# Softplus pass of stick-breaking attention: a run of folds is cut at the block that closes a part of the sums

**Profiler page.** The page is one execution under the profiler, slowest core; times in us unless marked ns, Lnnn a source line. Parts: engine busy times, 40 slices in busy tenths (PEclk is TensorE's granted clock), DMA queues, the critical chain, the costliest instruction groups (busy, mean ns, idle before and its releaser), DMA issues.

```text
span 1285.7 us, 23756 instructions; the slowest of 8 cores (1279.9 to 1285.7 us)
## 1 busy us (share of the span) xinstructions
PE 1198.1 (93%) x7812; PEld 503.5 (39%) x7812; DVE 723.0 (56%) x1195; ACT 821.5 (64%) x984; POOL 121.9 (9%) x201
## 2 busy tenths in 40 slices
PE   3799999998999999999999999999899799999997
PEld 1444445433343333344333344333234244444443
DVE  2449885565766676577567657656611333232266
ACT  4626772888988888888889888888854112112132
POOL 2300010001000101000000000000021021100023
PEclk9999999999999999999999999999899899999999
DMA  9755549304121323132222221141049445451634
GB/s 237 156 88 94 87 98 211 61 31 90 57 57 51 78 69 55 54 74 54 54 65 66 49 76 58 41 83 57 19 114 239 40 40 58 38 80 17 227 137 161
DMA packets 134822, 110.05 MB, mean 86 GB/s; under 512 B 85936, under 2 KB 115248, under 8 KB 134704
## 3 DMA queue, kind: packets, MB, share of 16 engines
q1 hardware_dynamic: 69920, 84.04, 21.0%
q0 software_dynamic: 64784, 24.48, 17.8%
HBM read 103.94 MB, written 28.44 MB: 103 GB/s over the span
## 4 chain that ended last, share of the span: by engine, by line
PE 76%; ACT 12%; issue 7%; DMA 3%; DVE 1%; POOL 1%; ACTq 0%; DVEq 0%; POOLq 0%; SPq 0%
PE ps L841 11%; PE ps L977 9%; PE ps L860 8%; PE ps L709 7%; PE ps L659 6%; PE ps L705 5%; PE ps L969 5%; PE ps L992 4%; PE ps L911 4%; ACT wtb L1131 4%; PE ps L962 4%; ACT spt L1131 3%; PE ps L673 3%; PE ps L942 3%; PE ps L882 3%
## 5 line engine op out<-in xcount | busy, mean ns | idle before, releaser
L1131 ACT ACTIVATE wtb<-ps 128x1024 bf16<-128x1024 f32 (+2 forms) x320 | 273.7, 895 | 67.1 <-PE ps L841 56.6
L1131 ACT ACTIVATE spt<-ps 128x1024 bf16<-128x1024 f32 (+2 forms) x320 | 274.1, 896 | 32.9 <-PE ps L841 25.7
L841 PE MATMUL ps<-qT,kT 64*128 64x512 bf16 (+3 forms) x1280 | 215.4, 354 | 21.7 <-ACT spt L1131 10.5
L860 PE MATMUL ps<-spt,cb 128*128 128x512 bf16 (+3 forms) x640 | 173.0, 352 | 4.7 <-ACT wtb L1131 3.5
L1158 ACT ACTIVATE gs<-ps,bgate 128x512 f32<-128x512 f32 x64 | 43.9, 687 | 184.8 <-PE ps L977 184.7
L709 PE MATMUL ps<-hT,wst 128*128 128x512 bf16 x512 | 147.4, 382 | 0.0
L1498 DVE TENSOR_TENSOR tt<-ps,gs 128x512 f32<-128x512 f32 x64 | 44.2, 692 | 176.5 <-ACT gs L1158 176.5
L841 PEld LDWEIGHTS ps<-qT,kT 64*128 64x128 bf16 x1280 | 63.1, 93 | 191.6 <-issue 182.6
L977 PE MATMUL ps<-hT,wst 128*128 128x512 bf16 x512 | 117.0, 382 | 0.0
L911 PE MATMUL ps<-wtb,vtok 128*64 128x512 bf16 (+3 forms) x640 | 90.1, 359 | 0.6 <-ACT wtb L1131 0.5
L1256 DVE SCALAR_TENSOR_TENSOR acc<-xraw,convw,acc 128x2048 f32<-128x2048 f32 x36 | 84.6, 2349 | 5.0 <-ACT acc L1034 2.5
(11 more groups left out here) (146 smaller groups left out, 1491.0 us busy)
## 6 DMA issues: line engine op xcount, KB each, us to landing
seg<-cs_rows SPq DMA_DIRECT2D x32, 512.0 KB, 3.8
wst<-w_in POOLq DMA_DIRECT2D x32, 256.0 KB, 5.9
wst<-w_in POOLq DMA_DIRECT2D x5, 1024.0 KB, 12.9
region<-x SPq DMA_DIRECT2D x8, 512.0 KB, 13.2
xmore<-x SPq DMA_DIRECT2D x8, 512.0 KB, 14.0
sz_rows<-zst SPq DMA_DIRECT2D x32, 128.0 KB, 4.2
xs_rows<-xst SPq DMA_DIRECT2D x16, 256.0 KB, 3.2
xsc<-xs_rows SPq DMA_DIRECT2D x16, 256.0 KB, 2.8
```

Of the source, the lines that this page charges most:

```text
L841: ins = e.matmul(ps[b0 + a_][:, q0:512], lhsT=kT[par][pr, c * 128:(c + 1) * 128], rhs=qT[par][pr, Q * 512 + q0:(Q + 1) * 512], start=opens ...
L860: ins = e.matmul(ps[b0 + a_][:, q0:512], lhsT=CB(CI_NEGGE), rhs=sap[:, a_, :], start=opens, stop=not opens, skip_group_check=True)
L1131: e.activation(out=dst, in_=psall[:, b0:b0 + 2, q0:512], func=fn).then_inc(*weighed.up(n))
```

**Starting point.**

| | before |
|---|---|
| time, median of 3 runs | 1285.59 us (1285.19 to 1286.16) |
| the profiled execution's own time | 1287.24 us |
| its span (slowest core; the 8 cores: 1279.9 to 1285.7) | 1285.7 us |
| TensorE busy | 1198.1 us, 93% |
| ScalarE busy | 821.5 us, 64% |
| VectorE busy | 723.0 us, 56% |
| the chain that ended last | TensorE 76%, ScalarE 12%, issue 7%, DMA 3%, VectorE 1% |

**Computes.**

```python
def stick_breaking(q, k, v):
    for blk in range(L // SB_BLOCK):
        logits = jnp.einsum('bqhd,bkhd->bhqk', q[:, q0:kend], k[:, :kend]) * scale
        mask = ki < qi
        log_fail = jnp.where(mask, jax.nn.log_sigmoid(-logits), 0.0)
        between = lax.cumsum(log_fail, axis=3, reverse=True) - log_fail
        w = jnp.where(mask, jnp.exp(jax.nn.log_sigmoid(logits) + between), 0.0)
        outs.append(jnp.einsum('bhqk,bkhd->bqhd', w, v[:, :kend]))
```

**Modification.** When the blocks that are ready hold one that closes a part, the run now ends at that block; those behind it stay for a later call. Nothing is left out and no operation is new.

```diff
     def folds(seq, n, atleast):
 
         ready = list(itertools.takewhile(lambda T: T["n"] <= n - (5 if T["i"] >= 0 else 2), unfolded))
-        if len(ready) < atleast and not any(T["closes"] for T in ready):
+        ends = [k for k, T in enumerate(ready) if T["closes"]]
+        if len(ready) < atleast and not ends:
             return
+        if ends:
+            ready = ready[:ends[0] + 1]
         for T in ready:
             unfolded.remove(T)
             seq.append(T)
```

**Outcome.** Change in run time: -0.56%.

| | before | after |
|---|---|---|
| time, median | 1285.59 us (1285.16 to 1286.89) | 1279.16 us (1277.42 to 1279.98) |
| ratio after to before | | 0.9944, 95% interval 0.9932 to 0.9955 |
| the profiled execution's own time | 1287.24 us | 1277.45 us |
| spans of the 8 cores | 1279.9 to 1285.7 us | 1272.9 to 1275.9 us |

The change took 6.4 us off. On the 8 cores this stretch took 687.0 to 687.8 us before (median 687.2) and 680.3 to 681.4 us after (median 680.4): 6.8 us less.

The account below looks back on a forecast made before the run. The prediction took TensorE to set the pace in the Softplus pass. 7.6 us removed less about 0.6 us given back is 7 us off 1285.6, so 1278.6 us, from 1275.5 to 1283.0.

Parts of the forecast that it names:

- The cause: Rounds with quarters (2, 1): TensorE's wait for VectorE's copy of the carry, mid-run of seven folds, should vanish almost whole.
- TensorE sets the pace there: Softplus pass: TensorE works with almost no gap, so what it loses is lost to the kernel unless a later wait absorbs it.
- The size of the removed wait: Eight (2, 1) rounds: TensorE's wait for the carry copy, 7.6 us in 8 waits, 0.95 us each, counted as removed.
- well over the 0.42 us of the copy: Between closing fold and dependent folds: block 9's logits and other work were claimed to outlast the 0.42 us copy.
- The 0.6 us given back: Sum of the forecast: about 0.6 us given back against 7.6 us removed.
- a few tenths: Behind narrow block 13: the longer run of folds may cost ScalarE a few tenths.
- The way to a slower kernel: Runs behind blocks 9 and 13 each delay next logits 0.62 us: 9.9 against 7.6 us, 1287.9 us; slower 0.05.

**Why the prediction was right.**

It forecast 1278.6 us from 1275.5 to 1283.0 us, faster; the kernel took 1279.16 us, 6.4 us less than before.

**The cause holds.** The kernel became faster because TensorE no longer stands still for VectorE's copy of the sums. In the eight Softplus passes of quarters (2, 1), TensorE folded seven blocks in one run with the block that closes a part of the sums in its middle. Behind that block it stood until VectorE had copied the sums out of the PSUM bank. With the run cut there, a background matmul and the next logits go ahead of the folds that need the copy. TensorE's wait for the copy, as the view of waits lists it, fell from 7.6 to 2.1 us, and the attention passes, from the first fold to the last, became 6.8 us shorter, 6.5 us of it between the two copies of quarter 2 in each round. Runs that changed one thing each bear it out. With the cut alone the passes took 680.9 us instead of 687.2 us. With the later folds alone moved, and the wait left in, they took 689.2 us. With the folds where the change puts them, but VectorE's copy held up by two more copies, the wait came back to 7.7 us and the passes to 686.3 us.

**That TensorE sets the pace there** was right. A wait of TensorE in this stretch is paid nearly one for one: 5.6 us of wait put back by the two more copies made 5.9 us, and 1.6 us of wait taken away, by putting VectorE's copy ahead of a multiply and leaving TensorE's program alone, gave 1.3 us.

**The size of the removed wait was wrong.** The prediction set the whole 7.6 us down as removed, since the work now in between was "well over the 0.42 us of the copy". The copy was the wrong measure. What has to be covered is the time from the last fold of the part to the first fold that may follow the copy, and that was and is 1.06 us in five of the rounds: VectorE takes its work in program order, and a multiply of 0.68 us stands ahead of the copy there. In the kernel before this is plain in one row, the multiply that begins while the folds run:

```profile
369.58 0.68 DVE L1360 TENSOR_TENSOR yA<-xsc,hv 128x512 f32<-128x512 bf16 x1
```

It runs to 370.26, and the copy begins at 370.18, 0.50 us after the folds' end at 369.68. Where nothing stands in its way the copy begins 0.18 us after that end. In the changed kernel the copy again begins 0.50 us after the folds' end (367.25 against 366.75). The Trainium skill, "PSUM — Partial Sum Buffer", section "Engine vs sequencer instructions", states that VectorE's queue is strictly first in, first out. The trace agrees: the copy does not pass the multiply.

TensorE now has two groups of matmuls to do meanwhile, of 0.39 us each and overlapping, and these cover 0.64 us. Of the 1.06 us 0.42 us remain, five times, which is the listed 2.1 us. In the three rounds where the multiply is out of the way the whole hand-over takes 0.75 us, before and after, so that 0.11 us remain, too short for that view to list. One of them in the changed kernel (core 3; the folds before it end at 277.11, the logits at 277.75):

```profile
277.29 0.42 DVE L1439 CAST carry<-ps 128x256 bf16<-128x256 f32 x1
277.36 0.39 PE L844 MATMUL ps<-qT,kT 64*128 64x512 bf16 x2
...
277.86 0.62 PE L885 MATMUL ps<-spt,fold_c 128*32 128x256 bf16 x16
```

So 8 times 0.64 makes about 5.1 us removed, not 7.6 us.

**The 0.6 us given back, for the longer run of folds behind block 13, was wrong too, on the other side.** The prediction gave no working for it beyond "a few tenths". A stand of 0.23 us of ScalarE behind block 13 is new in the round read, but it cost nothing: from the last copy of quarter 2 to that of quarter 1 the eight rounds took 62.44 us, and 62.64 us before. Instead the passes became about 1.7 us shorter than the removed wait explains (6.8 less 5.1). Most of this fits the folds themselves, fewer runs of them for the same work. In one round of the kernel before, blocks 4 to 11 were folded in three pieces of 0.51, 0.62 and 0.29 us, the last of them here:

```profile
375.22 0.29 PE L882 MATMUL ps<-spt,fold_c 128*32 128x256 bf16 x4
```

They are now in two of 0.62 us: 0.18 us less, or 1.4 us in eight rounds. Over the whole kernel the folds' line was busy 51.1 us before and 49.7 us after on the slowest cores (51.0 to 51.6 and 49.6 to 50.4 us on all 8), with the same 1152 matmuls:

```profile
L882 PE MATMUL ps<-spt,fold_c 128*32 128x256 bf16 (+1 forms) x1152 | 51.1, 273 | 8.3 <-DVE carry L1436 7.6 <-DVE spt L1426 0.7
...
L885 PE MATMUL ps<-spt,fold_c 128*32 128x256 bf16 (+1 forms) x1152 | 49.7, 273 | 3.2 <-DVE carry L1439 2.1 <-DVE spt L1429 0.7
```

With the cut alone, or with the later folds alone moved, three pieces are left, and it did not fall (51.0 us or more on every core). So the shorter work is shown; that it made the passes shorter by as much is argued, since the number of pieces was not varied by itself. The two errors, some 2.4 us of wait that stayed and some 2.3 us on the side of the moved folds, nearly cancel. That the forecast came within 0.6 us of the measured time is luck; that it named the cause is not.

**The way to a slower kernel** was that the runs of folds behind the logits of blocks 9 and 13 would each hold up the next logits by 0.62 us. ScalarE's stand before the softplus falls instead, in the view of its waits, from before

```profile
ACT spt L1131 <- PE ps L841: 25.7, 54, 1.7
```

to after

```profile
ACT spt L1134 <- PE ps L844: 16.8, 59, 0.4
```

(us, times, longest). The long stands of 1.69 us are gone, and no wait is over 0.4 us. A milder form of that rival did show with the later folds alone moved: TensorE then waited 8 times more for ScalarE (12.7 us instead of 10.1 us on one core), because ScalarE was still late from its long stand. In the changed kernel the logits of block 13 still wait so in five of the eight rounds, 1.7 us in all on core 3, but other such waits became shorter: their sum is 10.4 to 10.7 us on the 8 cores, and was 10.1 to 11.2 us before.

**What to carry to other kernels.**

When one engine's run of work has a hand-over to another engine in its middle, end the run there and put independent work of the first engine between: no fold was added or dropped and the copy stayed the same, and some 5 us of standing went. Measure what has to be covered from the end of the producer to the start of the consumer, with the queue of the engine in between, not by the length of the copy: here 1.06 us for a copy of 0.42 us. What is covered is only as long as the work that stands between, so look at both before counting the whole wait as won.

**What the runs showed of the hardware.**

A hand-over from TensorE to VectorE and back costs 0.75 us for a copy of 0.42 us, even when VectorE is free: 0.18 us from the modelled end of the folds to the copy and 0.15 us from the copy's end to the next fold. All 8 rounds with the copy moved ahead of the multiply stood at 0.75 us, and so did three rounds of the kernel before. With a multiply of 0.68 us in front of the copy, begun while the folds still ran, it is 1.06 us.

The folds (32 columns of the array, 256 columns of input each) took 0.29 us for 4 matmuls, 0.51 us for 12 and 0.62 us for 16. So some 0.18 us of a run do not grow with its length, an estimate from these three, and fewer, longer runs are shorter in all.
